# Turning the attention output through the probability banks, one whole group at a time

### What is the reference?

```python
s = jnp.einsum('bqgrd,bkgd->bgrqk', qg, k) * scale      # scores, plus a bias
p = jax.nn.softmax(s, axis=-1)
o = jnp.einsum('bgrqk,bkgd->bqgrd', p, v)               # 64 columns for each head
y = o.reshape(bsz, n, hq * 64) @ w_out                  # the output projection
```

### Which lines change?

The table `turn_steps` goes. A group's chunks are now all turned in one place, in iteration `8 * g + 9` (the last group in the last iteration, as before), on every engine. They go through banks 4 and 5, the two of the probabilities, in place of the accumulator. For that TensorE first waits until the probabilities of the current unit have been copied out (`copied(u)`), and from the first turn on `turn_probabilities` waits each time until every chunk turned so far has been read by VectorE (`chunk_lo`). ScalarE copies and VectorE subtracts in the same iteration; before, VectorE was one iteration later. The wait of `values` on `chunk_lo` goes. The number of transposes, copies and subtractions is the same.

```diff
-                self.turn_steps, self.turned_by, n = {}, {}, 0
+                self.turn_at, self.turn_n = {}, {}
+                n = 0
                 for g in sorted(turns):
-                    for p in range(len(turns[g]) // 4):
-                        at, bank = 8 * g + 9 + 2 * p, 6 + g % 2
-                        if 8 * g + 8 >= len(units):
-                            at, bank = len(units), 6 + (g + p) % 2
-                        self.turn_steps.setdefault(at, []).append((g, p, bank, n))
-                        n += 1
-                    self.turned_by[g] = n
+                    self.turn_at[min(8 * g + 8, len(units) - 1)] = g
+                    self.turn_n[g] = n
+                    n += len(turns[g]) // 4
                 self.turn_total = n
...
-                def turn(g, p, bank, k):
+                def turn(g):
                     pe.wait_ge(self.out_done, g + 1)
-                    if k:
-                        pe.wait_ge(self.chunk_lo, k - (bank != 6 + g % 2))
-                    for j in range(4):
-                        m = pe.transpose(ps[:, bank, 128 * j:128 * j + 128], self.turns[g][4 * p + j][0], ident[:, :])
-                    m.then_inc(self.chunk_turned, 1)
+                    for c in range(0, len(self.turns[g]), 4):
+                        if turns_done[0] >= 2:
+                            pe.wait_ge(self.chunk_lo, turns_done[0] - 1)
+                        for j in range(4):
+                            m = pe.transpose(ps[:, 4 + turns_done[0] % 2, 128 * j:128 * j + 128],
+                                             self.turns[g][c + j][0], ident[:, :])
+                        m.then_inc(self.chunk_turned, 1)
+                        turns_done[0] += 1
...
                             pe.wait_ge(self.by_dve if t % 2 else self.by_act, self.evacs(t - 1, t % 2))
+                        if turns_done[0]:
+                            pe.wait_ge(self.chunk_lo, turns_done[0])
...
                         pe.wait_ge(self.out_done, g - 1)
-                        if g - 2 in self.turned_by:
-                            pe.wait_ge(self.chunk_lo, self.turned_by[g - 2])
...
-                    for step in self.turn_steps.get(u, ()):
-                        turn(*step)
+                    if u - 1 in self.turn_at:
+                        copied(min(u, len(units) - 1))
+                        turn(self.turn_at[u - 1])
...
-                    for g, p, bank, k in self.turn_steps.get(u, ()):
-                        act.wait_ge(self.chunk_turned, k + 1)
-                        for j in range(4):
-                            m = act.activation(self.turns[g][4 * p + j][1], ps[:, bank, 128 * j:128 * j + 128], ACT.Copy)
-                        m.then_inc(self.chunk_hi, 1)
+                    if u - 1 in self.turn_at:
+                        g = self.turn_at[u - 1]
+                        for c in range(0, len(self.turns[g]), 4):
+                            k = self.turn_n[g] + c // 4
+                            act.wait_ge(self.chunk_turned, k + 1)
+                            for j in range(4):
+                                m = act.activation(self.turns[g][c + j][1], ps[:, 4 + k % 2, 128 * j:128 * j + 128],
+                                                   ACT.Copy)
+                            m.then_inc(self.chunk_hi, 1)
...
-                    for g, p, bank, k in (*(self.turn_steps.get(u - 1, ())),
-                                          *(self.turn_steps.get(u, ()) if u == len(units) else ())):
-                        dve.wait_ge(self.chunk_hi, k + 1)
-                        for j in range(4):
-                            hi, lo = self.turns[g][4 * p + j][1:]
-                            m = dve.tensor_tensor(lo, ps[:, bank, 128 * j:128 * j + 128], hi.bitcast(F32), ALU.subtract)
-                        m.then_inc(self.chunk_lo, 1)
+                    if u - 1 in self.turn_at:
+                        g = self.turn_at[u - 1]
+                        for c in range(0, len(self.turns[g]), 4):
+                            k = self.turn_n[g] + c // 4
+                            dve.wait_ge(self.chunk_hi, k + 1)
+                            for j in range(4):
+                                hi, lo = self.turns[g][c + j][1:]
+                                m = dve.tensor_tensor(lo, ps[:, 4 + k % 2, 128 * j:128 * j + 128],
+                                                      hi.bitcast(F32), ALU.subtract)
+                            m.then_inc(self.chunk_lo, 1)
```

More of the change, by code:

```diff
@@ L700, in tensor @@
                 tmp, units = self.tmp, self.units
+                turns_done = [0]
                 ready(pe)
```

### What does the profiler show before the change?

How to read it: one execution, slowest core, us unless ns; L and a number is a source line. 1 busy time by engine, 2 the same in 40 slices (tenths; PEclk the granted TensorE clock), 3 DMA queues, 4 the chain that set the end, 5 groups by cost and what they waited for, 6 DMA issues and landing times. The chain is left out here.

```text
span 4180.7 us, 52474 instructions
## 1 busy us (share of the span) xinstructions
PE 3860.3 (92%) x18974; PEld 3159.9 (76%) x18974; DVE 2392.3 (57%) x4248; ACT 1518.8 (36%) x2600; POOL 125.0 (3%) x188
## 2 busy tenths in 40 slices
PE   7999989999899998999969999699999679898999
PEld 5888767888688877788848888488888448586887
DVE  5767764676676676566633354355555445444565
ACT  3223263222322327322255464322221454543232
POOL 1000000000100001000000000000000000000000
PEclk9999899999999989999989999899999789999999
DMA  7443203442644310344211110121210100002332
GB/s 248 141 131 117 70 21 115 133 141 86 239 138 125 125 63 14 126 131 138 79 62 47 51 45 28 46 61 61 65 60 30 57 30 1 26 6 85 96 95 76
DMA packets 101485, 356.11 MB, mean 85 GB/s; under 512 B 11107, under 2 KB 14691, under 8 KB 100536
## 3 DMA queue, kind: packets, MB, share of 16 engines
q1 hardware_dynamic: 74020, 266.03, 20.2%
q0 software_dynamic: 18304, 70.33, 5.2%
q10 hardware_dynamic: 8980, 17.33, 1.2%
HBM read 347.83 MB, written 16.30 MB: 87 GB/s over the span
## 5 line engine op out<-in xcount | busy, mean ns | idle before, releaser
L197 PE MATMUL ps<-h_hi,w_hi 128*128 128x512 f32 (+1 forms) x2824 | 1097.1, 388 | 82.0 <-DVE w_lo L175 47.2
L168 ACT ACTIVATE w_hi<-w_raw 128x1024 fp32r<-128x1024 f32 x494 | 522.4, 1059 | 1669.7 <-PE ps L199 1552.5
L175 DVE TENSOR_TENSOR w_lo<-w_raw,w_hi 128x1024 fp32r<-128x1024 f32 x494 | 604.2, 1224 | 853.5 <-ACT w_hi L168 853.0
L198 PE MATMUL ps<-h_lo,w_hi 128*128 128x512 f32 (+1 forms) x2824 | 1085.0, 384 | 0.0
L199 PE MATMUL ps<-h_hi,w_lo 128*128 128x512 f32 (+1 forms) x2824 | 1083.5, 384 | 0.0
L197 PEld LDWEIGHTS ps<-h_hi,w_hi 128*128 128x128 f32 x2824 | 539.5, 191 | 203.2 <-DVE w_lo L175 53.1
L198 PEld LDWEIGHTS ps<-h_lo,w_hi 128*128 128x128 f32 x2824 | 539.7, 191 | 103.2 <-issue 2.4
L199 PEld LDWEIGHTS ps<-h_hi,w_lo 128*128 128x128 f32 x2824 | 538.7, 191 | 104.1
L197 PE MATMUL ps<-a_hi,w_hi 128*128 128x512 f32 x1472 | 549.9, 374 | 11.8 <-DVE x L562 8.5
L198 PE MATMUL ps<-a_lo,w_hi 128*128 128x512 f32 x1472 | 546.9, 372 | 0.0
L199 PE MATMUL ps<-a_hi,w_lo 128*128 128x512 f32 x1472 | 545.6, 371 | 0.0
(11 more groups left out here) (267 smaller groups left out, 4526.5 us busy)
## 6 DMA issues: line engine op xcount, KB each, us to landing
w_raw<-in_w_first SPq DMA_DIRECT2D x316, 512.0 KB, 3.6
w_raw<-in_w_mlp SPq DMA_DIRECT2D x128, 512.0 KB, 3.6
shared<-in_w_ada POOLq DMA_DIRECT2D x96, 512.0 KB, 4.5
w_raw<-in_w_even SPq DMA_DIRECT2D x26, 512.0 KB, 3.7
w_raw<-in_w_odd SPq DMA_DIRECT2D x24, 512.0 KB, 3.6
bias_rows<-bias_line ACTq DMA_DIRECT2D x2, 5120.0 KB
near_stage<-near_bias POOLq DMA_DIRECT2D x32, 256.0 KB, 2.9
shared<-silu_cond POOLq DMA_DIRECT2D x4, 1024.0 KB, 8.1
```

The costliest lines, as they stand in the source:

```text
L168: act.activation(self.hi[:, n % H, :], self.raw[:, n % R, :], ACT.Copy).then_inc(self.hi_done, 1)
L175: dve.tensor_tensor(self.lo[:, n % self.n_hl, :], self.raw[:, n % self.n_raw, :], self.hi[:, n % self.n_hl, :].bitcast(F32), ALU.subtract) ...
L197: pe.matmul(out, lhs[0], rhs[0], start=start, stop=False)
L198: pe.matmul(out, lhs[0], rhs[1], start=False, stop=False)
```

### How long did it take before?

| what | us |
|---|---|
| median of 3 runs | 4180.96 |
| lowest and highest run | 4180.69 and 4182.23 |
| the profiled execution | 4182.23 |
| its span (first to last instruction) | 4180.7 |
| TensorE busy | 3860.3 (92%) |
| VectorE busy | 2392.3 (57%) |
| ScalarE busy | 1518.8 (36%) |

### Faster or slower?

Change in run time: +1.7%.

The changed kernel takes 4251.6 us (median; runs from 4245.0 to 4256.2) against 4181.6 us, a ratio of 1.0166 with a 95% interval of 1.0148 to 1.0183: 70 us slower. The forecast was 4237, in a range of 4209 to 4268.

A forecast was written before the change was run, and what follows sets the result against it. TensorE was taken as the bound in the even layer's latent part and the odd layer, with no engine full among 2-block units. Terms 10.1 + 15.0 + 13.6 + 17 = 56 us gave 4237 us, range 4209 to 4268.

The forecast's parts named there:

- Which turns count: Over all five attentions, 17 turns lose time: 8 two-chunk among 2-block units, 3 in the even layer's latent part, 6 odd-layer.
- The stall in the even layer: Latent part, 3 two-chunk turns: TensorE goes on 3.81 us late, 0.45 given back, 3.36 us lost each, 10.1 us together.
- in the odd layer: Six one-chunk turns: TensorE goes on 2.50 us late each, nothing given back, 15.0 us together.
- The stall among 2-block units: Eight two-chunk turns, first block and even layer's context part: 3.83 us late, up to 2.1 given back, net 13.6 us together.
- The new wait for the current unit's copy: At a turn among 2-block units it delays the transposes by 0.3 us, still far ahead of ScalarE's copies, so costs nothing.
- The third wait: About 296 later probability transpose groups also wait for a chunk_lo value long reached: taken as 0, at most 15 us.
- The clock: Behind 14 of the 17 stalls TensorE's clock falls to half, 1.2 us each, 17 us; bounds 0 and 29 us.
- That the clock stays: Rival for the 17 turns: TensorE stalls but its clock does not fall, 39 us, 4220 us; chance 0.22.
- The long version: Rival: nothing given back among 2-block units, full low stretch after every stall, waits cost 5; 90 us, 4271; chance 0.11.
- The faster version: Rival among 2-block units: TensorE does not stand and 1.2 us is given back in each of 8 turns; 4171; chance 0.03.
- Nothing hid the chain: Answers the no-change rival: copies and subtractions are hidden, or stalls fall where TensorE is behind anyway; 4181; chance 0.04.
- VectorE's standing in line for the copies: At a turn, the next probability copy and bias behind VectorE's waiting instruction need TensorE's next steps, so no second delay.

### Why the prediction came out as it did

The sign and the mechanism were right; the size was 14 us short (56 against 70), and one term carries it: the clock. Inside the attentions the terms measured 38 for the stalls and 33 for the clock, where the sum had 39 and 17.

- *Which turns count* (17 of 22, three kinds): right. The ends of the attentions hardly changed (0.2 us from the last unit to the projection in each of the first three), and the lost time stands in the units right behind the 17 turns.
- *The stall in the even layer* (3.36 us each) and *in the odd layer* (2.50 us each): right. With the clock held up, unit 17 to 18 takes 7.01 us in the even layer where it took 3.14, less the 0.45 us that the second chunk no longer takes later and 0.05 in the interval behind: 3.37. In the odd layer it is 6.25 where it was 3.68, less 0.05: 2.52.
- *The stall among 2-block units* (1.7 us net): right, and for the reason given. With the clock held up each of the first block's attentions is 4.8 and 4.1 us longer for three turns, 1.4 to 1.6 each; the late start (3.89 us) is partly given back by six units in 6.9 us where they took 9.3.
- *The new wait for the current unit's copy* (0.3 us, under cover): right. Among 2-block units the turn stands 1.88 us after unit 17 where it stood 1.53, and the copies start 3.2 us after it in both.
- So the three stall terms together, 39 us on paper, measured 38.0. The waits themselves came to 46.4 us in 17 places, where the prediction had 47.
- *The third wait* (0, up to 15): 0, measured alone. Nor did each group get one more instruction: the changed program has 73 more for 296 groups (52547 against 52474).
- *The clock* (14 stretches of 1.2 us, 17 in all): the step that was mis-sized. It measured 32.9 us in the attentions, beyond even the upper bound of 29. The count was short (16 stretches, not 14), since the one-chunk stalls of 2.32 us brought the low clock as well, five times of six; and the price was short, 2.1 us for each in place of 1.2. The first turn of four of the five attentions was followed not by 3.4 us but by 6.8 or 10.2 us at half clock; in the even layer TensorE was at work nearly all the while (9.12 of 10.20 us). A stretch of 3.4 us itself cost what the prediction had at most: 1.7 us in the even layer, where unit 35, the second behind a turn, comes 4.29 us after unit 34, and 2.63 us with the clock held up. It was the time at half clock, 75 us in all and not 14 times 3.4, and the mean of 1.2 that were too low. The sign for it was on record: unit 19 was to follow unit 18 by 2.7 us, and it came 5.07 us behind. The bound had been taken from the shortest low stretch of the trace, and the earlier trace rows lead into a longer one: there the clock was 0.50 in the earlier trace rows from 637.6 to 641.0, and in the window behind it, to 644.4, as well. The page on the clock gate in the Trainium skill ("TensorE: Matmul & The Clock Gate", Part 1) names the two levels that these windows show. Of the two falls in the earlier trace rows only the first follows a stall; ahead of the second, from 1589.9 to 1593.3, TensorE was busy for 3.02 of 3.40 us.
- *The rivals.* That the clock stays fell to the windows and to the kernel with TensorE kept at work. The long version was near in its clock (29 us for 32.9) and wrong in the rest: the 2-block units did give time back, and the third wait cost nothing. The faster version needed the wait to be over at the end of the transposes; it came 2.86 us after. Nothing hid the chain.

The prediction said that VectorE's standing in line for the copies would not be a second delay. For the changed kernel that held, but only because TensorE stands too: alone, in the kernel before, it costs about 3 us in each attention of the first block.

Open: what decides whether a stall brings the low clock and how long it stays. It is not the length of the stall alone. In the changed kernel the first turn of the first odd attention stalls for 2.32 us as the five others do, and no low stretch follows; with the copies early, 1.9 us in the odd layer brought one 2 times of 6, and with wide copies 1.95 us 6 times of 6. Nor is it always the first turn that has the long stretch: with the copies early one of 6.8 us follows the second turn of the second attention (from 1633.9). Open too is why the changed kernel's granted clock was a little higher outside the attentions, where the 6 us went.

### What carries over to other kernels?

Before work is moved into a buffer that the bottleneck engine needs next, the whole chain that frees the buffer has to be added up, from the start of its first link (here 1.7 us in line on ScalarE) and not from the length of its links. A buffer that has just been read and that nobody needs for eight iterations is worth more than one that is free now.

Here TensorE's stalls of 2.3 to 3.2 us cost 38 us by themselves and 33 more because the clock fell and the work behind them ran at half speed; work of no use that bridged the gap paid (about 35 us). Where small copies stood ahead of critical ones in ScalarE's program, one wide instruction, and an iteration in which the next probability copy is VectorE's, made the kernel before 21 us faster.

### What was not expected of the hardware?

- Stalls of 2.3 to 3.2 us on TensorE, which was otherwise busy, were followed by a granted clock of 0.50 in 16 of 17 cases, for 75 us in all. With stalls of 1.9 to 2.2 us (copies earlier) it was 9 of 17, for 37 us; with 1.95 to 2.63 us (wide copies) 14 of 17; with at most 1.0 us left of them (TensorE kept at work by transposes), none.
- The clock stayed at 0.50 for up to 10.2 us with TensorE busy for 9.12 of them.
